# Two attention layers and a recurrent block: the order of turns, mask and score products on TensorE

## The chip, the cores and the metric

One core of a Trainium2 chip runs the whole program. The metric is the time on the device in microseconds (us), the median of several runs.

## The reference

A residual stream x of 512 tokens by 2048 channels passes a causal attention layer with decaying scores (32 heads of 64), a sliding-window attention layer, and a block of two recurrent branches. The change touches the first attention alone:

```python
def fox_attention(q, k, v, log_f):
    ...
    c = jnp.cumsum(log_f, axis=1).transpose(0, 2, 1)
    def one_block(args):          # 4 blocks of 128 query rows
        qi, ci, i = args
        s = jnp.einsum('bqhd,bkhd->bhqk', qi.astype(jnp.float32), kf) * scale
        s = s + ci[..., None] - c[:, :, None, :]
        mask = key_pos[None, :] <= qpos[:, None]
        s = jnp.where(mask[None, None], s, NEG_INF)
        p = jax.nn.softmax(s, axis=-1).astype(v.dtype)
        return jnp.einsum('bhqk,bkhd->bqhd', p, v)
```

## The kernel before

The projections are matmuls of 128x128 weights with 512 columns, three for each product of 32-bit numbers split in a high and a low part (L280 to L286). The first attention goes through 16 pairs of heads; a pair has 8 steps, one for each head and block of 128 queries, with 128 to 512 keys. Its work is strung between the projection products of the next blocks of columns: `fox_pe_side` is called at each half slot, and a table says which steps stand there (every second half slot for the 14 middle pairs, every half slot for most of the first and the last pair). A step k writes the scores of its unit to one of two banks with two products of 32-bit data (L307, L308) and a bf16 product of the identity with the causal mask for the last 128 keys (L309); then it turns (transposes) the probabilities of unit k-1 (L317, one to four 128x128 blocks). VectorE takes the row maximum (L744) once the scores are whole, ScalarE the exponential (L577), VectorE divides by the sum (L751), which the turn waits for, and then the turned block is copied out of its bank (L602).

Of the kernel before, what the change touches and what calls it, by code (L numbers as in the profile page):

```python
# [15 lines left out]
P = 128  # L16
# [61 lines left out]
def build(nc, a, out):  # L78
    with ExitStack() as ctx:
        def sb(name, shape, dt=F32):  # L80
            return ctx.enter_context(nc.sbuf_tensor(name, shape, dt))

        def sem(name):
            return ctx.enter_context(nc.semaphore(name))
# [13 lines left out]
        identb = sb("identb", [P, P], BF16)  # L98
        maskb = sb("maskb", [P, 2 * P], BF16)
# [43 lines left out]
        def programs():  # L143
# [16 lines left out]
            q_ones, k_sums = [area_split[:, fx.at + 2 * SEQ * i:fx.at + 2 * SEQ * (i + 1)].rearrange("p (e n) -> p e n", e=2)  # L160
                              for i in range(2)]
# [11 lines left out]
            q_both, k_twice = [area_split[:, fx.at + 2 * SEQ * i:fx.at + 2 * SEQ * (i + 1)].rearrange("p (e n) -> p e n", e=2)  # L173
                               for i in range(2)]
# [51 lines left out]
            s_done, max_ready, p_exp, p_norm = sem("scores"), sem("row_max"), sem("p_exp"), sem("p_normed")  # L226
# [21 lines left out]
            def steps_at(c, s, halves=(0, 1)):  # L248

                table = FIRST if c == 0 else LAST if c == PAIRS - 1 else NORMAL  # L250
                return [k for k, half in enumerate(table) if half - 2 * s in halves]
# [42 lines left out]
            def fox_scores(pe, c, k):  # L294
                n, e, b = 8 * c + k, k // TT, k % TT
                nk = (b + 1) * P
                bank = S_BANK[n % 2]
                if k == 0:
                    pe.wait_ge(qk_hi, 4 * c + 4)
                    pe.wait_ge(qk_lo, 4 * c + 4)  # L300
                    pe.wait_ge(qk_copied, 4 * c + 4)
                    pe.wait_ge(fc_in, 64 * (c + 1))
                if n >= 2:
                    pe.wait_ge(p_exp, n - 1)

                w = max(nk, 2 * P)
                pe.matmul(bank[:, 0:w], q_both[:, e, b * P:(b + 1) * P], k_twice[:, e, 0:w], start=True, stop=False)  # L307
                pe.matmul(bank[:, 0:w], q_ones[:, e, b * P:(b + 1) * P], k_sums[:, e, 0:w], start=False, stop=False)  # L308
                pe.matmul(bank[:, nk - P:nk], identb[:], maskb[:, P:2 * P], start=False, stop=True).then_inc(s_done, 1)  # L309

            def fox_turn(pe, c, k):
                n = 8 * c + k
                pe.wait_ge(p_norm, n + 1)
                if n:
                    pe.wait_ge(t_out, n)
                for kb in range(k % TT + 1):
                    mm = pe.transpose(T_BANK[:, kb * P:(kb + 1) * P], prob[:, n % 2, kb * P:(kb + 1) * P], ident[:])  # L317
                mm.then_inc(t_done, 1)

            def fox_v(pe, c):  # L320
                pe.wait_ge(bank_free[2], FOX0 + c + 1)
                if c:
                    pe.wait_ge(o_out, c)
                else:
                    pe.wait_ge(f_abs, 1)
                for t in range(TT):
                    mm = pe.transpose(O_BANK[:, t * P:(t + 1) * P], v_raw[:, t * P:(t + 1) * P], ident[:])
                mm.then_inc(v_turned, 1)

            def fox_values(pe, c):  # L330

                pe.wait_ge(t_out, 8 * c + 8)
                pe.wait_ge(v_out, c + 1)
                for kb in range(TT):
                    for e in range(2):
                        hs = slice(e * HD, (e + 1) * HD)
                        mm = pe.matmul(O_BANK[hs, kb * P:SEQ], vt[:, kb, hs], probts[e][:, kb, kb * P:SEQ],  # L337
                                       start=(kb == 0), stop=(kb == TT - 1))
                        if kb == TT - 1:
                            mm.then_inc(pv_done, 1)  # L340

            def fox_pe_side(pe, b, s, half):

                for c in (b - 2, b - 1):
                    if 0 <= c < PAIRS:
                        for k in steps_at(c, s + 8 * (b - 1 - c), (half,)):
                            if k == 3:
                                fox_v(pe, c)
                            if k == 9:
                                fox_values(pe, c)  # L350
                            if k < 8:
                                fox_scores(pe, c, k)
                            if 1 <= k <= 8:
                                fox_turn(pe, c, k - 1)


            def x_block(b):
# [152 lines left out]
            def first_pe(pe):  # L510
                for b in range(RW0):
# [16 lines left out]
                    for point in products(pe, b, by_channel, y_hi if outp else h_hi, y_lo if outp else h_lo, needs):  # L528
                        s = point // 8
                        if SWA0 <= b <= OUT1:  # L530
                            behind = (b - SWA0) % 2 == 0 or b == OUT1
                            for k in swa_steps(g - behind, 8 * behind + s, (point % 8,)) if g >= behind else ():
                                swa_step_pe(pe, g - behind, k)
                        if point % 8 in (3, 7) and b <= OUT0 + 1:
                            fox_pe_side(pe, b, s, point % 8 // 4)
                        if point % 8 != 3:
                            continue
                        if x_block(b):
                            x_turn_side(pe, b, s)
                        if SWA0 <= b < OUT1 and (b - SWA0) % 2 == 1 and s < 2:  # L540
                            swa_turn_pe(pe, g, s)
# [1649 lines left out]
```

## Time and profile before

| | us |
|---|---|
| median of 3 runs (lowest, highest) | 3119.99 (3115.92, 3124.51) |
| the profiled execution's span | 3114.6 |
| TensorE busy | 3019.7 (97%) |
| VectorE busy | 1697.0 (54%) |
| ScalarE busy | 1213.4 (39%) |
| L307, 128 score products | 44.0 |
| L308, 128 products | 41.4 |
| L309, 128 mask products | 29.4 |
| L317, 320 turns of 128x128 | 56.7 |

The profiled execution's own time stands as its span. The steps of the first attention lie between 84 and 879 us. A matmul's busy time in the profile runs on past the start of the next one, since matmuls are pipelined: the distance between two starts says what one costs in the stream, not its duration.

### The profile page before, as it was taken

What the parts mean: (1) busy time and instruction counts of PE and PEld (TensorE: products, weight loads), DVE (VectorE), ACT (ScalarE), POOL (GpSimd) and SP (SyncE); (2) the same over time, 40 slices, a digit from 0 to 9 for tenths busy, and PEclk for the clock granted to TensorE, in tenths of its full rate; (3) what the DMA queues carried; (4) which work ended last, traced back from release to release, by engine and by line L of the source; (5) the groups of instructions that cost most, each with busy time, mean ns of one, the idle gap of its engine ahead of it and who ended that gap; (6) DMA issues with size and microseconds to landing.
All of it is one profiled execution on the core that took longest, in us unless ns stands there. A gap on an engine that the chain in (4) does not pass through costs nothing.

```text
span 3114.6 us, 39362 instructions
## 1 busy us (share of the span) xinstructions
PE 3019.7 (97%) x15418; PEld 2423.6 (78%) x15418; DVE 1697.0 (54%) x2880; ACT 1213.4 (39%) x2131; POOL 283.4 (9%) x517
## 2 busy tenths in 40 slices
PE   9999999999999999999999999999999999999897
PEld 7778787878788877777778868787787887868786
DVE  6554545454543336556553364656666666565647
ACT  5443434343433324434343333434444343434422
POOL 0110101010100000000000002202022020212001
PEclk9999999999999999999999999999999999999999
DMA  4222222222243321221233322212222131224334
GB/s 164 82 77 84 78 82 82 82 82 82 82 135 131 106 88 62 68 75 62 68 122 134 122 85 80 83 55 90 75 70 90 61 97 56 89 72 140 135 129 155
DMA packets 86007, 288.99 MB, mean 93 GB/s; under 512 B 12080, under 2 KB 12720, under 8 KB 85568
## 3 DMA queue, kind: packets, MB, share of 16 engines
q1 hardware_dynamic: 69696, 243.66, 23.9%
q0 software_dynamic: 16128, 42.81, 4.5%
q8 instruction: 124, 2.03, 0.3%
q14 instruction: 59, 0.48, 0.1%
HBM read 261.13 MB, written 25.17 MB: 92 GB/s over the span
## 4 chain that ended last, share of the span: by engine, by line
PE 83%; DVE 9%; ACT 4%; issue 2%; DMA 1%; POOL 1%; DVEq 0%; ACTq 0%; SPq 0%; POOLq 0%
PE bank L280 14%; PE bank L282 14%; PE bank L281 14%; PE bank L284 7%; PE bank L286 7%; PE bank L285 7%; PE bank L1370 2%; PE bank L1301 1%; PE bank L1306 1%; DVE mc_split L736 1%; PE bank L337 1%; PE bank L317 1%; ACT mc_split L568 1%; PE bank L472 1%; PE bank L485 1%
## 5 line engine op out<-in xcount | busy, mean ns | idle before, releaser
L280 PE MATMUL bank<-ma_split,mc_split 128*128 128x512 f32 x2304 | 957.1, 415 | 12.7 <-DVE ma_split L890 7.7
L736 DVE TENSOR_TENSOR mc_split<-mc,mc_split 128x1024 fp32r<-128x1024 f32 x434 | 534.9, 1233 | 790.1 <-ACT mc_split L568 789.0
L282 PE MATMUL bank<-ma_split,mc_split 128*128 128x512 f32 x2304 | 905.8, 393 | 0.0
L281 PE MATMUL bank<-ma_split,mc_split 128*128 128x512 f32 x2304 | 902.4, 392 | 0.0
L568 ACT ACTIVATE mc_split<-mc 128x1024 fp32r<-128x1024 f32 x434 | 457.8, 1056 | 658.5 <-PE bank L284 349.6
L280 PEld LDWEIGHTS bank<-ma_split,mc_split 128*128 128x128 f32 x2304 | 436.8, 190 | 121.5 <-issue 49.1
L282 PEld LDWEIGHTS bank<-ma_split,mc_split 128*128 128x128 f32 x2304 | 434.6, 189 | 97.0
L281 PEld LDWEIGHTS bank<-ma_split,mc_split 128*128 128x128 f32 x2304 | 436.9, 190 | 78.7 <-issue 4.4
L284 PE MATMUL bank<-mc_split,ma_split 128*128 128x512 f32 x576 | 230.2, 400 | 5.0 <-DVE mb L1780 3.4
L286 PE MATMUL bank<-mc_split,ma_split 128*128 128x512 f32 x576 | 225.3, 391 | 0.0
L285 PE MATMUL bank<-mc_split,ma_split 128*128 128x512 f32 x576 | 224.7, 390 | 0.0
L284 PE MATMUL bank<-mc_split,mb_split 128*128 128x512 f32 x512 | 202.2, 395 | 1.0 <-DVE mc L973 1.0
L286 PE MATMUL bank<-mc_split,mb_split 128*128 128x512 f32 x512 | 199.6, 390 | 0.0
L285 PE MATMUL bank<-mc_split,mb_split 128*128 128x512 f32 x512 | 199.3, 389 | 0.0
L577 ACT ACTIVATE mc<-bank,stat 128x128 f32<-128x128 f32 (+3 forms) x128 | 67.5, 528 | 286.2 <-DVE stat L744 286.0
L284 PEld LDWEIGHTS bank<-mc_split,ma_split 128*128 128x128 f32 x576 | 108.7, 189 | 27.1 <-issue 6.6
L286 PEld LDWEIGHTS bank<-mc_split,ma_split 128*128 128x128 f32 x576 | 108.4, 188 | 23.4
L285 PEld LDWEIGHTS bank<-mc_split,ma_split 128*128 128x128 f32 x576 | 108.7, 189 | 20.9
L612 ACT ACTIVATE mc<-bank,stat 128x256 f32<-128x256 f32 (+1 forms) x128 | 55.8, 443 | 153.8 <-DVE stat L836 153.8
L284 PEld LDWEIGHTS bank<-mc_split,mb_split 128*128 128x128 f32 x512 | 96.2, 188 | 21.0 <-issue 1.9
L286 PEld LDWEIGHTS bank<-mc_split,mb_split 128*128 128x128 f32 x512 | 96.1, 188 | 20.4
L285 PEld LDWEIGHTS bank<-mc_split,mb_split 128*128 128x128 f32 x512 | 96.2, 188 | 18.9
(366 smaller groups left out, 3732.6 us busy)
## 6 DMA issues: line engine op xcount, KB each, us to landing
mc<-in_w SPq DMA_DIRECT2D x434, 512.0 KB, 3.5
x<-mc POOLq DMA_DIRECT2D x8, 1024.0 KB, 5.2
y<-mb_split SPq DMA_DIRECT2D x28, 256.0 KB, 2.5
ma_split<-y POOLq DMA_DIRECT2D x28, 256.0 KB, 4.5
mb<-in_xt SPq DMA_DIRECT2D x8, 512.0 KB, 9.5
mc<-in_x POOLq DMA_DIRECT2D x4, 1024.0 KB, 5.7
mc<-x POOLq DMA_DIRECT2D x4, 1024.0 KB, 6.5
mats<-mc POOLq DMA_DIRECT2D x32, 128.0 KB, 2.2
```

What stands on the lines that cost most here:

```text
L280: mm = pe.matmul(banks[j][:], wh[:, c], act_hi[:, kt, :], start=(kt == 0), stop=False)
L281: pe.matmul(banks[j][:], wl[:, c], act_hi[:, kt, :], start=False, stop=False)
L282: last = pe.matmul(banks[j][:], wh[:, c], act_lo[:, kt, :], start=False, stop=(kt == KT - 1))
L284: mm = pe.matmul(banks[j][:], act_hi[:, kt, c], wh, start=(kt == 0), stop=False)
L285: pe.matmul(banks[j][:], act_hi[:, kt, c], wl, start=False, stop=False)
L286: last = pe.matmul(banks[j][:], act_lo[:, kt, c], wh, start=False, stop=(kt == KT - 1))
L317: mm = pe.transpose(T_BANK[:, kb * P:(kb + 1) * P], prob[:, n % 2, kb * P:(kb + 1) * P], ident[:])
L568: act.activation(w_high[:, s % NH, :, :], w_raw[:, s % NR, :, :], ACT.Copy).then_inc(w_hi, 1)
L577: act.activation(prob[:, n % 2, 0:nk], S_BANK[n % 2][:, 0:nk], ACT.Exp, bias=nmax[:, k:k + 1], accum_out=rsum[:, k:k + 1]).then_inc(p_exp, 1)
L612: ins = act.activation(sprob[:, n % 2, e, 0:nk], S_BANK[e][:, 2 * P * (n % 2):2 * P * (n % 2) + nk], ACT.Exp, bias=nmax2[:, i + e:i + e + ...
L736: dve.tensor_tensor(w_low[:, s % NR, :, :], w_raw[:, s % NR, :, :], w_high[:, s % NH, :, :].bitcast(F32), ALU.subtract).then_inc(w_lo, 1)
L1370: mm = pe.matmul(to[:, c], lhs[:, c * P:(c + 1) * P], frm[:, c], start=True, stop=True)
```

## The change

In a step the turn of unit k-1 now stands ahead of the scores of unit k. In the scores, the mask product comes first and opens the group in the bank; the two score products add to it, and the last of them signals that the scores are whole. Operands, sizes and the number of instructions stay the same.

```diff
                 w = max(nk, 2 * P)
-                pe.matmul(bank[:, 0:w], q_both[:, e, b * P:(b + 1) * P], k_twice[:, e, 0:w], start=True, stop=False)
-                pe.matmul(bank[:, 0:w], q_ones[:, e, b * P:(b + 1) * P], k_sums[:, e, 0:w], start=False, stop=False)
-                pe.matmul(bank[:, nk - P:nk], identb[:], maskb[:, P:2 * P], start=False, stop=True).then_inc(s_done, 1)
+                pe.matmul(bank[:, nk - P:nk], identb[:], maskb[:, P:2 * P], start=True, stop=False, skip_group_check=True)
+                pe.matmul(bank[:, 0:w], q_both[:, e, b * P:(b + 1) * P], k_twice[:, e, 0:w], start=False, stop=False,
+                          skip_group_check=True)
+                pe.matmul(bank[:, 0:w], q_ones[:, e, b * P:(b + 1) * P], k_sums[:, e, 0:w], start=False, stop=True,
+                          skip_group_check=True).then_inc(s_done, 1)
...
+                            if 1 <= k <= 8:
+                                fox_turn(pe, c, k - 1)
                             if k < 8:
                                 fox_scores(pe, c, k)
-                            if 1 <= k <= 8:
-                                fox_turn(pe, c, k - 1)
```

## Rows read from the trace of the kernel before

**Rows 1.** Timeline of TensorE around step 1: start, length (us), line, tiles, shape, count.
```profile
305.37 0.39 PE L282 MATMUL bank<-ma_split,mc_split 128*128 128x512 f32 x1
305.59 0.28 PE L307 MATMUL bank<-mc_split 128*128 128x256 f32 x1
...
305.83 0.23 PE L309 MATMUL bank<-maskb,identb 128*128 128x128 bf16 x1
...
306.25 0.39 PE L281 MATMUL bank<-ma_split,mc_split 128*128 128x512 f32 x1
```

**Rows 2.** Timeline of TensorE around step 0, which has no turn.
```profile
327.55 0.23 PE L309 MATMUL bank<-maskb,identb 128*128 128x128 bf16 x1
...
327.91 0.39 PE L281 MATMUL bank<-ma_split,mc_split 128*128 128x512 f32 x1
```

**Rows 3.** Timeline around a step of the last pair; in brackets, idle time and releaser.
```profile
860.37 0.33 PE L307 MATMUL bank<-mc_split 128*128 128x384 f32 x1
...
861.11 0.44 PE L317 MATMUL bank<-ident,mc 128*128 128x128 f32 x2 [0.15 <-DVE mc L751]
```

## The prediction

> TensorE bounds the kernel where the change acts: the first attention's steps are strung between the split projection products, and TensorE is busy nearly throughout. So only what shortens or lengthens TensorE's own stream counts; an earlier or later release of VectorE or ScalarE doesn't.
>
> The change removes no instruction. It makes other neighbours. Before, two projection products start 0.22 us apart [rows 1], 0.23 us in round numbers. From the mask's start to the start of the second product behind the step is 0.42 us; less one product, mask and one turn cost 0.19 us [rows 1]. In a step without a turn the same stretch is 0.36 us, so a mask with a 32-bit product behind it costs 0.13 us, over twice the 0.06 us that its 128 columns would take at the pace of the 256-column score products (0.24 us for two) [rows 1, 2]. So some 0.07 us are exposed when the array goes from the mask back to 32-bit weights.
>
> After, the mask stands ahead of the score products, and keeps that 0.13 us. The last turn now has the short 16-bit mask behind it instead: between 0.06 us, columns alone, and 0.12 us. The products that follow the scores find their weights behind a long 32-bit product. Sum: 0.19 to 0.25 us against 0.19 us, so 0 to 0.06 us more in each of 7 x 16 = 112 steps with a turn; I take 0.01 us, 1 us in all.
>
> The turns also stand earlier. In the last pair one turn waited 0.15 us for VectorE at 861.11 us; its step began at 860.37 us [rows 3]. Placed at the step's head it would wait about 0.7 us, 0.6 us more. Only the dense steps of the first and last pair can do this, and most have time to spare: 1 to 2 us in all.
>
> The strongest way to the other side: if a mask ahead of the scores exposes nothing, since the bank and the moving data follow a 16-bit product freely, 128 masks save about 0.07 us each, 9 us, for 3111 us.
>
> I predict 3122 us, within 0.3% of before, with a range of 3114 to 3129 us; the chance of faster by over 0.3% is 0.09, of within 0.3% 0.84, of slower by over 0.3% 0.07.

## The result and the profile after

| | before | after |
|---|---|---|
| median (lowest to highest), 8 runs each | 3116.55 us (3114.64 to 3124.51) | 3125.38 us (3121.14 to 3128.65) |
| span of the profiled execution | 3114.6 us | 3122.6 us |

The ratio is 1.0023, with a 95% interval from 1.0014 to 1.0033: 0.2% slower, which the scatter of the runs doesn't explain, though their ranges overlap. The medians differ by 8.8 us, the ratio stands for 7.2 us (4.4 to 10.3 us), and the two traces differ by 8.0 us. It is the traces that are taken apart here.

The timeline of TensorE after, around the step that answers to [rows 1] (start, length in us, line, tiles, shape, count):

```profile
306.27 0.39 PE L282 MATMUL bank<-ma_split,mc_split 128*128 128x512 f32 x1
306.50 0.27 PE L319 MATMUL bank<-ident,mc 128*128 128x128 f32 x1
306.61 0.22 PE L307 MATMUL bank<-maskb,identb 128*128 128x128 bf16 x1
306.63 0.36 PE L308 MATMUL bank<-mc_split 128*128 128x256 f32 x1
306.83 0.28 PE L310 MATMUL bank<-mc_split 128*128 128x256 f32 x1
306.95 0.40 PE L280 MATMUL bank<-ma_split,mc_split 128*128 128x512 f32 x1
307.19 0.39 PE L281 MATMUL bank<-ma_split,mc_split 128*128 128x512 f32 x1
```

From the L282 ahead of the step to the L281 behind its first product it is 307.19 - 306.27 = 0.92 us; in [rows 1] it was 306.25 - 305.37 = 0.88 us. So this step is 0.04 us longer. The turn's own row shows where a part went: the turn at 306.50 us is followed by the mask at 306.61 us, so it takes 0.11 us of the stream. Before, by whole steps, it took 0.06 us: 0.43 us for a step with one turn and 0.37 us for a step without. A start row can mislead: L308 is shown 0.02 us after the mask, with a length of 0.36 us instead of the 0.28 us of L310, and the row ends at 306.99 us, so its start doesn't say what the mask cost. For this reason whole steps are compared here, over the same two projection products at either side.

The waits of TensorE after, between 80 and 900 us (waiting line, who released it, sum in us, times, longest):

```profile
PE bank L280 <- DVE mc L773: 3.5, 14, 0.3
PE bank L319 <- DVE mc L753: 0.6, 1, 0.6
PE bank L284 <- DVE mc L773: 0.2, 1, 0.2
```

Before, the same view has one row:

```profile
PE bank L317 <- DVE mc L751: 0.2, 1, 0.2
```

The first and the third row of after are new. L773 is where VectorE copies the first bank of a finished block of projection products (the queries of the next pair of heads) out of the bank; L280 is the first product of the next block, which needs that bank. This happens once in each of 15 pairs. The second row is the wait that the prediction had in mind: here is the step of [rows 3] after, with the wait in brackets.

```profile
866.22 0.35 DVE L753 TENSOR_SCALAR mc<-mc,stat 128x256 f32<-128x256 f32 x1
866.63 0.44 PE L319 MATMUL bank<-ident,mc 128*128 128x128 f32 x2 [0.61 <-DVE mc L753]
```

What stands at such an edge between two blocks is seen in the timeline. Before:

```profile
317.37 0.39 PE L282 MATMUL bank<-ma_split,mc_split 128*128 128x512 f32 x1
...
317.60 0.39 PE L307 MATMUL bank<-mc_split 128*128 128x512 f32 x1
317.83 0.39 PE L308 MATMUL bank<-mc_split 128*128 128x512 f32 x1
...
318.06 0.23 PE L309 MATMUL bank<-maskb,identb 128*128 128x128 bf16 x1
...
318.12 0.50 PE L317 MATMUL bank<-ident,mc 128*128 128x128 f32 x3
318.32 0.69 DVE L744 TENSOR_REDUCE stat<-bank 128x1 f32<-128x512 f32 x1 [0.36 <-PE bank L309]
...
319.05 0.69 ACT L577 ACTIVATE mc<-bank,stat 128x512 f32<-128x512 f32 x1 [2.34 <-DVE stat L744]
...
320.06 0.49 DVE L751 TENSOR_SCALAR mc<-mc,stat 128x512 f32<-128x512 f32 x1
...
320.46 0.68 DVE L771 SCALAR_TENSOR_TENSOR mc<-bank,mc 128x512 f32<-128x512 f32 x1
...
320.98 0.39 PE L282 MATMUL bank<-ma_split,mc_split 128*128 128x512 f32 x1
...
321.29 0.47 PE L280 MATMUL bank<-ma_split,mc_split 128*128 128x512 f32 x1
```

After:

```profile
318.34 0.40 PE L282 MATMUL bank<-ma_split,mc_split 128*128 128x512 f32 x1
...
318.57 0.49 PE L319 MATMUL bank<-ident,mc 128*128 128x128 f32 x3
...
318.90 0.22 PE L307 MATMUL bank<-maskb,identb 128*128 128x128 bf16 x1
...
318.93 0.47 PE L308 MATMUL bank<-mc_split 128*128 128x512 f32 x1
...
319.25 0.39 PE L310 MATMUL bank<-mc_split 128*128 128x512 f32 x1
...
319.67 0.69 DVE L746 TENSOR_REDUCE stat<-bank 128x1 f32<-128x512 f32 x1 [0.74 <-PE bank L310]
...
321.81 0.68 DVE L773 SCALAR_TENSOR_TENSOR mc<-bank,mc 128x512 f32<-128x512 f32 x1
...
322.01 0.39 PE L282 MATMUL bank<-ma_split,mc_split 128*128 128x512 f32 x1
...
322.64 0.47 PE L280 MATMUL bank<-ma_split,mc_split 128*128 128x512 f32 x1 [0.25 <-DVE mc L773]
```

Read it from the end. The last product of the block and the first of the next stand 321.29 - 320.98 = 0.31 us apart before and 322.64 - 322.01 = 0.63 us after. In both, the first product starts 0.15 us after VectorE's copy ends (320.46 + 0.68 = 321.14 us, and 321.81 + 0.68 = 322.49 us). And in both, the copy starts 2.14 us after the row maximum of step 7, the pair's last scores (320.46 - 318.32 and 321.81 - 319.67). The chain behind the scores is as long as it was; it starts later in the stream of TensorE, since three turns and the mask stand ahead of the last score product. Already before, the product came at 0.31 us where 0.23 us is the usual distance: the bank came free 0.08 us too late. The first products into the other three banks of the block, which were copied out in time, came at 0.23 us. There was no slack at this edge.

The wait view puts only 3.5 + 0.2 us on the edges, because it counts idle time behind the modelled end of a matmul. The distances of starts give 15 x (0.635 - 0.312) = 4.8 us (means over the 15 edges).

The whole account from the first step to the values of the last pair, worked out from starts (an edge is the distance over it; a step's cost is the distance from the product ahead of it to the second product behind it, less two products of 0.227 us):

| us | before | after | difference |
|---|---|---|---|
| 15 edges between blocks, 0.312 and 0.635 each | 4.7 | 9.5 | +4.8 |
| all steps between products | 134.9 | 139.1 | +4.2 |
| of these, the one wait of a turn | 0.15 | 0.61 | +0.5 |
| about 2600 other distances of products, 0.2286 and 0.2278 each | | | -2.0 |
| sum | | | +7.0 |

The stretch itself grew by 6.9 us (from the first score product's start to the last pair's values: 801.1 and 808.0 us), at a granted clock of 1.00 (2.4 GHz) in both. The other 1.1 us of the 8.0 us lie outside it: it began 0.8 us earlier and what follows it took 1.9 us more. These are single executions, and nothing in the later stages was changed. The clock differs there: behind 1800 us it stood at its lower level (a granted clock of 0.50, 1.2 GHz) for 62.8 us before and for 66.2 us after.

### The profile page after: what moved, and what is told of

The parts are those of the page before. It is cut to its first block, busy times and chain, and to the rows that moved or that the text cites. A ratio compares the mean times of both kernels' runs of the same rounds, so it can differ in the third digit from the quotient of the medians.

```text
span 3122.6 us, 39362 instructions
## 1 busy us (share of the span) xinstructions
PE 3022.6 (97%) x15418; PEld 2431.3 (78%) x15418; DVE 1695.8 (54%) x2880; ACT 1213.6 (39%) x2131; POOL 284.0 (9%) x517
## 4 chain that ended last, share of the span: by engine, by line
PE 82%; DVE 9%; ACT 4%; issue 2%; DMA 1%; POOL 1%; DVEq 0%; ACTq 0%; SPq 0%; POOLq 0%
PE bank L280 14%; PE bank L282 14%; PE bank L281 14%; PE bank L284 7%; PE bank L286 7%; PE bank L285 7%; PE bank L1372 2%; PE bank L1303 1%; PE bank L1308 1%; PE bank L319 1%; PE bank L339 1%; DVE mc_split L738 1%; PE bank L474 1%; ACT mc_split L570 1%; PE bank L1283 1%
## 5 line engine op out<-in xcount | busy, mean ns | idle before, releaser
L280 PE MATMUL bank<-ma_split,mc_split 128*128 128x512 f32 x2304 | 946.6, 411 | 16.0 <-DVE ma_split L892 7.6
L282 PE MATMUL bank<-ma_split,mc_split 128*128 128x512 f32 x2304 | 905.4, 393 | 0.0
L281 PE MATMUL bank<-ma_split,mc_split 128*128 128x512 f32 x2304 | 902.6, 392 | 0.0
L280 PEld LDWEIGHTS bank<-ma_split,mc_split 128*128 128x128 f32 x2304 | 436.1, 189 | 127.8 <-issue 54.0
L282 PEld LDWEIGHTS bank<-ma_split,mc_split 128*128 128x128 f32 x2304 | 434.7, 189 | 96.3
L281 PEld LDWEIGHTS bank<-ma_split,mc_split 128*128 128x128 f32 x2304 | 436.7, 190 | 78.8 <-issue 4.4
L746 DVE TENSOR_REDUCE stat<-bank 128x1 f32<-128x128 f32 (+3 forms) x128 | 62.6, 489 | 92.1 <-PE bank L310 92.1
L284 PEld LDWEIGHTS bank<-mc_split,mb_split 128*128 128x128 f32 x512 | 96.1, 188 | 21.1 <-issue 2.2
L286 PEld LDWEIGHTS bank<-mc_split,mb_split 128*128 128x128 f32 x512 | 96.1, 188 | 20.4
```

The lines of the kernel that those rows point to most:

```text
L280: mm = pe.matmul(banks[j][:], wh[:, c], act_hi[:, kt, :], start=(kt == 0), stop=False)
L281: pe.matmul(banks[j][:], wl[:, c], act_hi[:, kt, :], start=False, stop=False)
L282: last = pe.matmul(banks[j][:], wh[:, c], act_lo[:, kt, :], start=False, stop=(kt == KT - 1))
L284: mm = pe.matmul(banks[j][:], act_hi[:, kt, c], wh, start=(kt == 0), stop=False)
L286: last = pe.matmul(banks[j][:], act_lo[:, kt, c], wh, start=False, stop=(kt == KT - 1))
L746: dve.tensor_reduce(nmax[:, k:k + 1], S_BANK[n % 2][:, 0:nk], AX_X, ALU.max, negate=True).then_inc(max_ready, 1)
```

## The experiments

All four were timed beside the same runs of the kernel before, whose median there is 3118.77 us (26 runs). Against that the kernels are compared by their ratios. The kernel after is known by its own ratio, 1.0023. "The stretch" is the one above, from the first score product to the last pair's values: 801.1 us before, 808.0 us after.

**Step 7 turned back.** The kernel after, but in the last step with scores of each pair the scores stand ahead of the turn.

```diff
+                            if k == 7:
+                                fox_scores(pe, c, k)
                             if 1 <= k <= 8:
                                 fox_turn(pe, c, k - 1)
-                            if k < 8:
+                            if k < 7:
                                 fox_scores(pe, c, k)
```

> The kernel after the change, but in step 7 of every pair the scores stand ahead of the turn again (the mask stays first). Theory A, the late signal: at the end of a block VectorE empties the first bank only behind step 7's row maximum and division, and these start 0.38 us later when three turns and the reordered mask stand ahead of the scores' end, so the first product of the next block comes 0.63 us behind the last one of this block instead of 0.31 us. With step 7 turned back that distance should fall from 0.63 to 0.31 to 0.36 us, 15 times, and the kernel should win back 4 to 5 us of the 8.8 us: about 3121 us. Theory B, the neighbours alone (an exposed change between 16-bit and 32-bit products in every step): only 16 of 128 steps change, the time stays within 1 us of 3125 us.

Measured: 3120.93 us, ratio 1.0010 (1.0001 to 1.0019). The timeline of the same edge (a few rows of TensorE and VectorE):

```profile
319.11 0.69 DVE L748 TENSOR_REDUCE stat<-bank 128x1 f32<-128x512 f32 x1 [0.43 <-PE bank L310]
...
321.25 0.68 DVE L775 SCALAR_TENSOR_TENSOR mc<-bank,mc 128x512 f32<-128x512 f32 x1
...
321.76 0.39 PE L282 MATMUL bank<-ma_split,mc_split 128*128 128x512 f32 x1
...
322.08 0.47 PE L280 MATMUL bank<-ma_split,mc_split 128*128 128x512 f32 x1
```

The edge is back at 322.08 - 321.76 = 0.32 us (mean of 15: 0.314 us), the chain is 2.14 us again, and the wait on VectorE's copy is gone from the view of waits. The steps cost 139.5 us, 0.4 us more than after. The stretch took 803.0 us, 5.0 us less than after. By the ratios about 4 us of the loss went (1.0023 less 1.0010 of 3118.8 us); their intervals overlap from 1.0014 to 1.0019, so the rows carry more of the weight here than the times. With 16 of 128 steps put back, all of the gain in the trace is at the edges. Theory A holds; B, under which the edges would have stayed at 0.63 us, falls.

**Step 7 alone.** The kernel before, with the order turned in step 7 only.

```diff
+                            if k == 7:
+                                fox_turn(pe, c, k - 1)
                             if k < 8:
                                 fox_scores(pe, c, k)
-                            if 1 <= k <= 8:
+                            if 1 <= k <= 8 and k != 7:
                                 fox_turn(pe, c, k - 1)
```

> The kernel before, but in step 7 of every pair the turn of unit 6 stands ahead of the scores (mask last as before). Theory A: the signal of the scores comes three turns, 0.34 us, later; the distance between the last product of a block and the first of the next grows from 0.31 to about 0.6 us, 15 times, and the kernel becomes 4.5 to 5.5 us slower, about 3121 us. Theory B: 16 steps at 0.05 to 0.07 us, about 1 us, 3117.5 us, and the distance stays at 0.31 us.

Measured: 3124.31 us, ratio 1.0023 (1.0014 to 1.0032). The edge in its timeline:

```profile
319.55 0.69 DVE L746 TENSOR_REDUCE stat<-bank 128x1 f32<-128x512 f32 x1 [0.71 <-PE bank L309]
...
321.69 0.68 DVE L773 SCALAR_TENSOR_TENSOR mc<-bank,mc 128x512 f32<-128x512 f32 x1
...
321.95 0.39 PE L282 MATMUL bank<-ma_split,mc_split 128*128 128x512 f32 x1
...
322.52 0.47 PE L280 MATMUL bank<-ma_split,mc_split 128*128 128x512 f32 x1 [0.18 <-DVE mc L773]
```

The distance is 0.57 us (mean 0.571 us), 3.9 us over the 15 edges, and the 16 changed steps add 0.07 us each (0.93 against 0.86 us), 1.1 us. The stretch grew by 5.4 us (to 806.5 us), inside the 4.5 to 5.5 us expected; the medians differ by 5.5 us, and the interval of the ratio allows 4.4 to 10 us. The expected 3121 us was missed because it was counted from 3116.5 us and the kernel before took 3118.8 us here.

**The mask first, the turn behind the scores.** Only the first part of the diff: the mask's product moves from the end to the head, and the last score product gives the signal.

```diff
+                pe.matmul(bank[:, nk - P:nk], identb[:], maskb[:, P:2 * P], start=True, stop=False, skip_group_check=True)
...
-                pe.matmul(bank[:, nk - P:nk], identb[:], maskb[:, P:2 * P], start=False, stop=True).then_inc(s_done, 1)
```

> The mask first, the turn behind the scores as before. Both theories: the block's edge hardly moves (the last score product ends about 0.05 us later than the mask did, less what the step itself is longer), 0.31 to 0.36 us. In each step the mask is followed by a 32-bit product (0.10 us, as in the trace of after) and the last turn too (0.12 us), 0.46 us for a step with 256 keys and one turn against 0.43 us: about 0.03 us in 112 steps, 3 to 4 us, 3120 us. If the mask's new place were free or a gain, 3117 us or less.

Measured: 3121.21 us, ratio 1.0014 (1.0004 to 1.0023). The timeline of its step 1:

```profile
305.92 0.39 PE L282 MATMUL bank<-ma_split,mc_split 128*128 128x512 f32 x1
306.15 0.23 PE L307 MATMUL bank<-maskb,identb 128*128 128x128 bf16 x1
306.19 0.36 PE L308 MATMUL bank<-mc_split 128*128 128x256 f32 x1
306.39 0.28 PE L310 MATMUL bank<-mc_split 128*128 128x256 f32 x1
306.51 0.27 PE L319 MATMUL bank<-ident,mc 128*128 128x128 f32 x1
306.54 0.48 PE L280 MATMUL bank<-ma_split,mc_split 128*128 128x512 f32 x1
306.85 0.40 PE L281 MATMUL bank<-ma_split,mc_split 128*128 128x512 f32 x1
```

The step takes 306.85 - 305.92 = 0.93 us against 0.88 us. The edges stand at 0.294 us, a little under the 0.31 to 0.36 us expected. The steps together cost 138.5 us, 3.6 us more than before, inside the 3 to 4 us expected. So this part costs its time in the steps and nothing at the edge. The stretch took 804.0 us, 2.9 us more than before. One thing goes against the prediction: here the turn has a long 32-bit product behind it, as before, and costs more all the same.

**The turn first, the mask last.** Only the second part of the diff.

```diff
+                            if 1 <= k <= 8:
+                                fox_turn(pe, c, k - 1)
                             if k < 8:
                                 fox_scores(pe, c, k)
-                            if 1 <= k <= 8:
-                                fox_turn(pe, c, k - 1)
```

> The turn ahead of the scores, the mask last as before. Theory A: 4.5 us from the block's edge (distance about 0.6 us), and besides the last turn is followed by a 32-bit product (0.12 us) and the mask too (0.13 us), 0.50 us for the step with one turn against 0.43 us: 0.06 us in 112 steps, 7 us. In all 3128 us. Theory B, without the edge: 3123.5 us.

Measured: 3127.96 us, ratio 1.0039 (1.0027 to 1.0052), the slowest of all. Its waits of TensorE between 80 and 900 us:

```profile
PE bank L280 <- DVE mc L771: 2.6, 14, 0.2
PE bank L317 <- DVE mc L751: 0.6, 1, 0.6
PE bank L284 <- DVE mc L771: 0.2, 1, 0.2
```

The edges stand at 0.576 us (3.9 us over 15), the steps cost 140.7 us (5.8 us more, with the 0.6 us wait in them); 4.5 and 7 us were expected. The stretch took 810.5 us, 9.4 us more than before. Again the edge comes with the turn, not with the mask.

The four orders of a step side by side, each in us of TensorE's stream (medians over the steps of a kind):

| order | 256 keys, 0 turns | 256 keys, 1 turn | 384, 2 turns | 512, 3 turns |
|---|---|---|---|---|
| scores, mask, turn (before) | 0.37 | 0.43 | 0.65 | 0.86 |
| turn, mask, scores (after) | 0.37 | 0.47 | 0.69 | 0.91 |
| mask, scores, turn | 0.37 | 0.48 | 0.70 | 0.92 |
| turn, scores, mask | 0.37 | 0.48 | 0.70 | 0.93 |

Without a turn the mask's place is worth nothing, 0.37 us either way. With turns, the order of before is the cheapest by 0.04 to 0.07 us: there the first turn behind the mask adds only 0.06 us, in each of the others 0.10 to 0.11 us.

## Why the prediction was right, and what it missed

The main cause: the scores of each pair's last step now end 0.38 us later behind the projection product that precedes the step (0.95 us before, 1.33 us after, to the row maximum), because three turns and the mask stand ahead of them. Of these 0.38 us the longer step itself takes up 0.05 us; the rest reaches the edge between two blocks of projection products. VectorE runs the row maximum, waits for ScalarE's exponential, divides, and only then copies out the bank that the next block of projections starts in; this chain is 2.14 us in both kernels, so the copy ends later and TensorE waits at 15 edges. The distance over the edge went from 0.31 to 0.63 us, 4.8 us in all. With the order put back in that one step alone the edge returned to 0.31 us, the stretch of the first attention fell from 808.0 to 803.0 us, and the ratio to before from 1.0023 to 1.0010; with the order changed in that one step alone, in the kernel before, the edge grew to 0.57 us and the kernel took 1.0023 times as long as before.

The forecast of 3122 us, with its range of 3114 to 3129 us, holds the measured 3125.38 us, and the likeliest case, within 0.3%, came. That it came so near is in part luck: the forecast was counted from 3119.99 us, the median of three runs, and the median of eight is 3116.55 us. The 3.4 us between them made up for half of the 6.8 us by which the change itself was forecast too small. Point by point:

- *TensorE's own stream bounds the stage, so a later release of VectorE doesn't count.* The first half is right, the second (that a later release costs nothing) is the step that failed. It was concluded from a list of waits that was nearly empty before. But a list of waits shows no slack: at the block's edge the bank came free 0.08 us later than the stream wanted it, hidden in a distance of 0.31 us between two starts with no idle time beside it. Here it cost 4.8 us, more than everything that the forecast had in its sum.
- *A step gets 0 to 0.06 us longer by its new neighbours, taken as 0.01 us, 1 us in all.* The bounds held, the size was low: 4.2 us in all, 3.7 us without the turn's wait, which over 112 steps is 0.03 us each. The step with one turn went from 0.43 to 0.47 us. The reason given, the short mask behind the last turn, does not hold: with the mask first and the turn behind the scores, a long 32-bit product follows the turn as before, and the step still takes 0.48 us. What counts is whether the turn stands directly behind the mask: there the first turn adds 0.06 us to a step, in the three other orders, with a longer product ahead of it, 0.10 to 0.11 us. Whether it is the turn or the mask that gets cheaper there, the runs don't part. That the mask itself costs as much in its new place was right: a step without a turn stayed at 0.37 us. (The 0.22 us read as the distance of two projection products is that of a projection and a score product; the usual distance is 0.227 us, and no sum changes by it.)
- *Turns would wait for VectorE in the dense steps of the first and last pair, one of them about 0.7 us, 1 to 2 us in all.* That one waited 0.61 us where it had waited 0.15 us; no other is listed. So the term was 0.5 us.
- *The strongest way to the other side, a mask that costs nothing beyond its columns ahead of the scores, for 3111 us.* It did not come. With the mask first as the only change, a step without a turn stayed at 0.37 us and one with a turn grew from 0.43 to 0.48 us; that kernel took 3121.2 us beside 3118.8 us before.
- The forecast's 2 us and the measured 8.8 us differ by a factor of four, though both lie within 0.3%. That the total came within 0.3% is the length of the kernel.

Why a turn is cheap behind the mask and not elsewhere is argued, not shown. "TensorE: Matmul & The Clock Gate" of the Trainium skill, in its section "Step-by-step: what each phase is for", says that TensorE pulls the load of the next weights ahead of matmuls in flight when the row groups don't conflict or the load goes to the background weight buffer. The trace agrees that loads run ahead: before, the load for a score product is shown at 305.60 us, 0.11 us before its matmul at 305.71 us. A 128-column product gives such a load little time to hide in. The loads of the 32-bit products are recorded with 0.19 us, those of a turn with 0.14 us, that of the mask with 0.10 us, and the order of before puts the load of the mask behind a long product and that of the turn behind the short one. The rows don't bear this out further: before, the mask's own load is shown at 305.83 us, at the start of its matmul and not ahead of it. No run here varied the load alone.

Apart from edges and steps, the projection products stood 0.0008 us closer together after, 2.0 us in all, which no run explains.

The part behind, from the first mask product of the second attention to the end, was not changed, and its times largely go with TensorE's clock. In the profiled execution before it took 1970.2 us, with 62.8 us at the lower level of the clock (1.2 GHz); in the 9 us ahead of its first fall, at 1845.5 us, TensorE had waited 4.3 us for VectorE. After the change it took 1972.0 us with 66.2 us there. With the scores of the last step put back ahead of its turn it took 1971.6 us with 63.7 us, with the order changed in that step alone 1973.8 us with 70.1 us, with only the mask moved 1970.2 us with 63.7 us, and with only the turn moved 1971.4 us with 66.0 us. So the 1.9 us more after the change stand beside 3.4 us more at the lower level; whether the change has a part in that or chance alone, one execution each doesn't tell. The runs that were only timed scatter in the same way: of the kernel before beside the experiments, 12 runs with a mean granted clock of 0.990 have a median of 3116.9 us and 10 runs with 0.989 one of 3120.4 us. At 0.990 alone the kernel after stands at 3124.4 us (7 runs), so 7.5 us of its loss are there at like clocks.

## What to carry to other kernels

When work is moved ahead of an instruction whose end starts a chain on other engines, follow that chain to the next bank or buffer that the busy engine needs, at the rarest place too: the edge of a block, not the middle. An empty list of waits doesn't say that there is slack; compare the distance of starts at the edge with the usual one, and take the release that comes last there. And a short product between long ones is priced by the distance of the long ones around it: the same four products (two score products, the mask and one turn) cost 0.43 to 0.48 us by their order alone.

## What the runs showed of the hardware

- The product that waited for a bank started 0.15 us after the recorded end of the copy that freed it, in each of the 15 edges of all six kernels (0.146 to 0.148 us), even where the waits list no idle time.
- The costs of the two moves in the steps did not add up: the mask moved alone cost 3.6 us in the steps, the turn moved alone 5.8 us, both together 4.2 us. With both, the turn and the mask stand side by side again, as they did before.
- A product of the identity with a 16-bit mask of 128 columns cost the stream the same at the head and at the end of a step without turns, 0.37 us for the three products.
- Between executions of the same kernel, a mean granted clock of 0.989 instead of 0.990 went with 3.5 us of 3120 us (medians of 10 and 12 runs before).
